# Moving the output projection behind the S5 gating product and the transposes in pass 2

**Profiler page.** One profiled execution on the slowest core, in us unless ns is written; L12 is line 12 of the kernel. 1 busy time (PEld: TensorE's weight loads), 2 busy tenths in 40 slices (PEclk: granted clock), 3 DMA queues, 4 the chain that ended last, 5 costly groups with the idle time before them and its releaser, 6 DMA issues.

```text
span 1142.9 us, 25674 instructions; the slowest of 8 cores (1129.6 to 1142.9 us)
## 1 busy us (share of the span) xinstructions
PE 1015.1 (89%) x9250; PEld 635.5 (56%) x9316; DVE 540.1 (47%) x1032; ACT 403.4 (35%) x880; POOL 264.9 (23%) x267
## 2 busy tenths in 40 slices
PE   0439699899999969989989899999999999999997
PEld 0326375767686758866777744444444444444464
DVE  4515576585567557876456522233223322332332
ACT  1204468765556413443424453003300330032011
POOL 1723433353335324433332310000000000000000
PEclk9969899998989989999989999999999999999999
DMA  9979477984286475785899797331033103310121
GB/s 171 172 137 193 86 163 148 196 183 96 70 162 146 130 141 122 187 214 170 163 223 230 222 211 149 110 111 38 1 111 111 56 26 104 111 38 28 56 93 56
DMA packets 120091, 146.70 MB, mean 128 GB/s; under 512 B 53512, under 2 KB 74632, under 8 KB 119968
## 3 DMA queue, kind: packets, MB, share of 16 engines
q1 hardware_dynamic: 86432, 89.08, 26.4%
q0 software_dynamic: 26624, 45.62, 25.6%
q10 hardware_dynamic: 6912, 10.36, 2.6%
HBM read 148.43 MB, written 42.21 MB: 167 GB/s over the span
## 4 chain that ended last, share of the span: by engine, by line
PE 72%; DMA 7%; DVE 6%; POOL 5%; issue 4%; ACT 3%; another core or an unknown queue 2%; SPq 1%; DVEq 0%; POOLq 0%; ACTq 0%
PE PS L1177 20%; PE PS L1153 19%; PE PS L1041 4%; PE PS L999 4%; PE PS L665 3%; PE PS L713 3%; DMA h2d<-arena 3%; PE PS L687 3%; POOL arena L2134 3%; DMA arena<-xin 2%; ACT arena L1228 2%; PE PS L1060 1%; PE PS L699 1%; PE PS L1158 1%
## 5 line engine op out<-in xcount | busy, mean ns | idle before, releaser
L1177 PE MATMUL PS<-arena 128*128 128x512 bf16 x1062 | 234.8, 379 | 1.4
L1153 PE MATMUL PS<-arena 128*128 128x512 bf16 x1024 | 221.8, 379 | 0.0
L1177 PEld LDWEIGHTS PS<-arena 128*128 128x128 bf16 x1088 | 105.8, 98 | 124.3
L1153 PEld LDWEIGHTS PS<-arena 128*128 128x128 bf16 x1024 | 100.1, 98 | 120.4
L2040 DVE TENSOR_TENSOR arena<-arena 128x512 bf16<-128x512 bf16 x136 | 57.4, 425 | 150.4 <-ACT arena L1499 150.1
L1499 ACT ACTIVATE arena<-PS 128x512 bf16<-128x512 f32 x136 | 80.1, 596 | 135.4 <-PE PS L1153 120.1
L2322 POOL TENSOR_TENSOR arena<-arena 128x1 f32<-128x1 f32 x17 | 9.3, 549 | 462.6 <-DVE arena L2076 436.6
L1228 ACT ACTIVATE arena<-PS,arena 128x128 bf16<-128x128 bf16 x256 | 92.9, 472 | 44.4 <-DVE arena L1664 15.1
L1505 ACT ACTIVATE arena<-arena 128x1024 bf16<-128x1024 f32 x16 | 16.9, 1057 | 220.1 <-DVE arena L2072 220.1
L2069 DVE TENSOR_TENSOR arena<-PS,arena 128x1024 f32<-128x1024 f32 x16 | 19.6, 1224 | 127.9 <-PE PS L1177 127.9
L687 PE MATMUL PS<-arena 128*128 128x512 bf16 x266 | 62.3, 388 | 19.0 <-ACT arena L1360 18.5
(11 more groups left out here) (203 smaller groups left out, 1523.3 us busy)
## 6 DMA issues: line engine op xcount, KB each, us to landing
arena<-xin SPq DMA_DIRECT2D x34, 512.0 KB, 7.7
x1d<-arena SPq DMA_DIRECT2D x17, 512.0 KB, 6.1
arena<-x1d SPq DMA_DIRECT2D x17, 512.0 KB, 4.8
arena<-w_in POOLq DMA_DIRECT2D x4, 2048.0 KB, 36.3
arena<-w_ada POOLq DMA_DIRECT2D x8, 1024.0 KB, 13.9
arena<-w_up POOLq DMA_DIRECT2D x8, 1024.0 KB, 15.0
arena<-w_down POOLq DMA_DIRECT2D x4, 2048.0 KB, 31.2
yout<-arena SPq DMA_DIRECT2D x16, 512.0 KB, 2.9
```

Source lines behind the costliest of these rows:

```text
L1153: ins = e.matmul(bank(2 + i % 4), lhsT=wup[k][:, pos * 128:(pos + 1) * 128], rhs=hTq[:, :, k, :], start=k == 0, stop=k == 7)
L1177: ins = e.matmul(bank(b + hf), lhsT=hid_of(g, j, f), rhs=wdn(f)[:, hf * 512:(hf + 1) * 512], start=n == 0 and f % 8 == 0, stop=n == 3 and ...
```

**Old kernel.**

| | us |
|---|---|
| median of 3 executions (lowest, highest) | 1147.02 (1141.69, 1147.41) |
| the profiled execution | 1144.44 |
| its span, slowest core | 1142.9 |
| spans of the eight cores | 1129.6 to 1142.9 |
| TensorE matmul busy (share of the span) | 1015.1 (89%) |
| VectorE busy | 540.1 (47%) |
| ScalarE busy | 403.4 (35%) |
| GpSimd busy | 264.9 (23%) |
| pass 2, first gate_r to last out_2 on TensorE | 395.2 to 660.3 |

**Computes.**

```python
ssm = jax.nn.gelu(ssm).astype(x.dtype)
ssm = ssm * jax.nn.sigmoid(jnp.einsum('blc,ce->ble', ssm, w_glu))
branch_r = jnp.einsum('blc,cd->bld', ret.astype(x.dtype), w_br)
branch_s = jnp.einsum('blc,cd->bld', ssm, w_bs)
merged = jax.nn.sigmoid(gate_r) * branch_r + jax.nn.sigmoid(gate_s) * branch_s
x = x + gt1 * jnp.einsum('bld,de->ble', merged, w_out)
h2 = rms_norm(x, norm2_g) * (1 + sc2) + sh2
```

**Change tried.** On TensorE, out_2(T-1) moves from its place behind gate_r(T) to behind the gating product and front_2(T-2). On VectorE, battn_2(T-1), which reads what out_2 wrote, moves behind the second half of the gating (gate_glu), and so does hT_dec.

```diff
--- before.py
+++ after.py
@@ -1099,8 +1099,6 @@
                 if T == 1:
                     e.wait_ge(p_cr, 1)
                     retT_1(16, 4)
-                if T >= 1:
-                    out_2(T - 1)
                 if T >= 1 and (glu_of(it)[0] is not None or it == IT_GLUD):
                     e.wait_ge(p_tr, 2 * T + 2)
                     if it == IT_GLUD:
@@ -1109,6 +1107,8 @@
                         glu(glu_of(it)[0], glu_of(it)[1], 1)
                 if T >= 2:
                     front_2(T - 2, 0)
+                if T >= 1:
+                    out_2(T - 1)
                 if T < TG:
                     gate_s(T)
                 if T == 0:
@@ -1984,17 +1984,10 @@
 
             for T in range(NT):
                 it = NT + T
-                if T == PD + 2:
-                    e.wait_ge(d_h2s, 16 * PD)
-                    e.wait_ge(p_mrg, 2 * T)
-                    e.wait_ge(m_A2, 4)
-                    hT_dec(NT + PD, 0, msf[0].rearrange("p a b -> p (a b)"), A2, sh2, h2T, 3)
                 if s_ended(it) is not None:
                     state_S5(s_ended(it))
                 if s_begun(it - 1) is not None:
                     inputs_S5(s_begun(it - 1))
-                if T >= 1:
-                    battn_2(T - 1)
                 if it == IT_GLUD:
                     gate_glu(8, ssmd.rearrange("p a b -> p (a b)"), ssmgd.rearrange("p a b -> p (a b)"))
                 elif T >= 1 and glu_of(it)[0] is not None:
@@ -2002,6 +1995,13 @@
                     if u == 1 and m == 0:
                         e.wait_ge(d_tss, 16 * (NT - TG))
                     gate_glu(n_glu(u, m), ssmU[u][:, m, :], ssmg[u % 2][:, m, :])
+                if T == PD + 2:
+                    e.wait_ge(d_h2s, 16 * PD)
+                    e.wait_ge(p_mrg, 2 * T)
+                    e.wait_ge(m_A2, 4)
+                    hT_dec(NT + PD, 0, msf[0].rearrange("p a b -> p (a b)"), A2, sh2, h2T, 3)
+                if T >= 1:
+                    battn_2(T - 1)
                 if T == 0:
                     Pm_1(16)
                 if s_begun(it - 1) is not None:
```

**Estimate beforehand.** TensorE was taken to set the pace in pass 2. The terms 9.3 + 3 + 1 - 1.7 - 2.5 gave 9 us, cut to 7.5 us for waits that come anyway: 1154.5 us, range 1145 to 1163.

**Effect.** New time over old: 1.0147, so slower.

The changed kernel takes 1161.74 us (median of 5 runs) against 1147.02 us for the kernel before: a ratio of 1.0147, 95% interval 1.0117 to 1.0177. (These two medians alone divide to 1.0128. The kernel before had a median of 1144.96 us in the runs taken beside the experiments, and 1161.74 over that is 1.0147.) It is slower by 13 to 20 us. Executions over 1200 us, in which one die ran longer at a lower granted clock, are left out of every ratio here. The profiled execution has a span of 1159.0 us, 16.1 us longer than the one before.

A forecast was written before the change was run, and what follows sets the result against it.

The forecast's parts named there:

- TensorE idles about 0.75 us for each gating product: Pass 2, tiles 1 to 13: the product waits for ScalarE's tanh to free bank 1; 9.3 us lost in all.
- 1.5 us more in each of two tiles whose merge is late, for the wait for the row: Pass 2, where gate_r ends well before the merge: the projection also waits for the normalised row; 3 us together.
- 1 us in the last three tiles: Pass 2, tiles without gating product: chain from projection to row gets about as long as the tile; 1 us more.
- the time given back, 1.7 us and 2.5 us: Pass 2: longer tile absorbs gate_r's wait for shifted rows, 1.7 us; earlier store shortens the hT_dec wait, 2.5 us.
- some of it falls into waits for data that come anyway: Pass 2: part of the 9 us sum vanishes in existing waits for data, leaving 7.5 us.
- The rival: Earlier transposes remove decode stall and half-speed clock, gaps vanish in DMA waits: about 1141 us; chance 0.11 (faster by over 0.5%).

**Why the prediction was right in direction and too small.**

The forecast was 1154.5 us, 7.5 us more than before; 1161.74 us were measured, 14.7 us more, and 16.1 us by the traces. The direction was right, and so were both mechanisms, the wait for the bank and the wait for the row. What failed is the size of the terms, above all of the first: a gap of 0.75 us for each gating product, which measured 1.27 us, and the discount at the end. The forecast's sum of 9 us, laid out by iteration, beside the growth of TensorE's periods (from one gate_r to the next, mean of the eight cores, us):

| iterations | forecast | measured |
|---|---|---|
| 1, 2, 4, 8, 9 | +3.3 | +6.2 |
| 3 | +0.8 | +2.0 |
| 5, 7 | +4.5 | +6.0 |
| 6, 12, 13 | +0.6 | +1.4 |
| 10, 11 | -1.0 | -2.3 |
| 14 to 16 and the rest | +1.0 | +2.9 |

**The main cause.** TensorE now meets two waits between gate_r and the output projection, where the projection used to follow gate_r at once. The gating product waits for bank 1, which ScalarE's tanh of gate_r must read first, and the transposes wait for a row that VectorE makes only after its merge. With the product in a free bank and the transposes back behind the projection, but the product still ahead of it, the kernel took 1.0032 times the time of before, against 1.0147 for the change: the two waits are most of the loss, four fifths by these ratios and 15 of 16 us by the traces. Each alone is costly: moving only the product gave 1.0116, moving only the transposes 1.0217. They overlap, so their losses do not add.

**Step: TensorE idles about 0.75 us for each gating product.** Mis-sized; this is the step that failed. It measured 1.27 us (in iteration 9 the period went from 11.91 to 13.18 us), and it stands in the sum twelve times. The forecast went from the end of gate_r to the end of the tanh in a timeline, and left out the 0.36 us from that end to the next matmul and the 0.16 us of drain that back-to-back groups hide. The Trainium skill, "TensorE: Matmul & The Clock Gate", section "Step-by-step: what each phase is for", says that the drain of one matmul overlaps the fill of the next, and that an isolated one cannot hide it. By that rule a wait costs TensorE more than its idle time, and the trace agrees: 1.27 us of period for 1.11 us of idle time. Adding nothing but a wait for this tanh ahead of the output projection, with nothing moved, made the kernel before 1.0179 times as long. In iteration 1 the forecast had 0.3 us, as other work would cover a part; it measured 1.1.

**Step: 1.5 us more in each of two tiles whose merge is late, for the wait for the row.** Somewhat too small, and one tile missing. With the gap it made 4.5 us for iterations 5 and 7; they gave 6.0, of which the larger gap explains 1.0. This term also left out the granted clock. In iteration 5 it was 0.50 of full speed (the 1.2 GHz level) from 498.5 to 502.0 us, behind 4.56 us without a matmul, and 1.00 ahead of them, and the decode tile's product of 16 matmuls took 1.87 us for 1.06. The kernel before had 1.00 behind its wait for the merge at the same place. Iteration 3 was not counted as a late one and gave 2.0 us, for the 0.75 of its gap. What 3, 5 and 7 share is in the program: in the iteration ahead of each, VectorE ends an S5 segment (unrot_S5) and makes the row behind it. In these three GpSimd's step ahead of the row (L2124) took 1.36 to 1.40 us, and 0.55 us in tiles without S5 work.

**Step: 1 us in the last three tiles.** Mis-sized: about 2.9 us. Iterations 14 and 15 took 12.15 and 12.13 us on seven of the eight cores; before, 15 took 11.05 us on all and 14 took 11.05 to 13.1 us. The chain from projection to row was right as a cause (the transposes wait 0.9 to 1.3 us for L1698), but it is longer than a tile by 1.1 us, where the forecast had it about equal.

**Step: the time given back, 1.7 us and 2.5 us.** Right in kind, too small. Iterations 12 and 13 had waits for ScalarE's shifted rows, and in iteration 6 gate_r ran at a clock of 0.50 on some cores (4.86 us for 3.74) behind such a wait in iteration 5. The three grew by only 1.4 us together, where three gaps are 3.8. In iterations 10 and 11 the change won 2.3 us in spite of two gaps, 2.5 us, so 4.8 us were given back. The forecast saw only the wait at hT_dec there. The rows of the kernel before:

```profile
569.29 3.00 PE L1060 MATMUL PS<-arena 128*128 128x128 bf16 x32 [2.44 <-DMA arena<-retd]
...
578.27 6.26 PE L999 MATMUL PS<-arena 128*128 128x128 bf16 x64 [3.62 <-DVE arena L1713]
```

TensorE also waited 2.0 to 2.9 us for a load (retd) on four of the eight cores, and the granted clock was 0.50 behind both waits, so that L1060 took 3.00 us for 1.95 and gate_r 6.26 us for 3.74. In the changed kernel no core waits for that load, and the wait at hT_dec is 0.9 to 1.8 us on four cores and gone on the others. With the transposes back behind the projection, or with the wait for the tanh alone and nothing moved, these two iterations came out at +0.1 us: there the gaps vanish in the waits but nothing more is won. So it is the transposes' earlier place that wins the 2.3 us, though cores differ here by as much; that the earlier store is the way to it is likely, and not shown. It is not enough alone: with only the transposes moved and VectorE's order left as before, the wait at hT_dec was 1.3 to 5.2 us on all eight cores.

**Step: some of it falls into waits for data that come anyway, 9 us cut to 7.5.** Wrong outside iterations 10 and 11. In those two the gaps did fall into such waits; in iterations 2, 4, 8 and 9 every core shows the gap at its full 1.27 us.

**The rival** (the kernel gets faster, as the decode stall goes and the gaps vanish in waits for DMA) came true in part, in iterations 10 and 11, for the 2.3 us above. It could not win, as the other iterations had few and short waits for DMA to take up their gaps (0.4 to 1.0 us, on some cores).

**What to carry to other kernels.**

Behind a group of matmuls, place first what needs nothing of that group. Work that reuses the group's PSUM bank pays the whole round trip through the engine that empties it, here 1.27 us each time. Before moving a piece ahead of another, look up for each operand where its maker stands in its own engine's queue: the row stood behind the merge, so in front of the projection, which needs the merge only, it turned a wait of 2.4 to 2.6 us into one of 4 to 6 (4.1 us in the changed kernel with GpSimd's sum moved ahead, 5.45 us with the product in a free bank, 6.1 us with only the transposes moved). And test two moves together and apart, as one wait can hide the other: here both together lost less than the transposes alone.

The Trainium skill, "Perfetto Trace Analysis", section "Optimization Strategy", says that the same gap repeating on the engine that should be saturated can mean that there is not enough PSUM for the next tile. Here the trace agrees in kind: a gap of 1.11 us stood in nearly every tile with a gating product, for a bank that was still to be read. But PSUM as a whole was not short: bank 7 was free, and with the product there iterations 8 and 9 are back at 11.92 and 12.13 us.

**What the runs showed of the hardware.**

A wait that ends with a PSUM bank being read costs TensorE more than the reader's own 0.60 us: 0.14 us from the last matmul to the start of the tanh, 0.36 us from its end to the next matmul, and 0.16 us of drain. Behind longer waits the granted clock was at half for some microseconds: with the product in bank 7, 5.45 us of idle time were followed by a granted clock of 0.50 (493.8 to 497.0) and 0.59 (497.0 to 500.0), and by 1.00 from 501.0 on, and out_2 took 6.02 us for 3.62. In the kernel before it was 0.50 behind waits of 2.44 and 3.62 us (570 to 572 and 578 to 582), but 1.00 behind one of 2.61 us (488 to 494). In the changed kernel it stayed at 1.00 across a wait of 1.11 us (570 to 585), where out_2 took 3.62 us.
